# Layer norms in one token-major pass, with g and b applied at the evacuations and in later passes

### What does this kernel compute?

```python
def layer_norm(x, g, b):
    xf = x.astype(jnp.float32)
    mu = xf.mean(-1, keepdims=True)
    var = jnp.square(xf - mu).mean(-1, keepdims=True)
    return ((xf - mu) * lax.rsqrt(var + LN_EPS) * g + b)

for l in range(DEPTH):                       # DEPTH = 2, ALPHA = (2 * DEPTH) ** 0.25
    m = token_mixer(x, cos, sin, w_in[l], ...)
    x = layer_norm(ALPHA * x + m, ln1_g[l], ln1_b[l])
    f = moe_ffn(x, router_w[l], ..., exp_w1[l], exp_w3[l], exp_w2[l], ...)
    x = layer_norm(ALPHA * x + f, ln2_g[l], ln2_b[l])
```

### What was edited?

The norm becomes one `tensor_scalar` per token half, `(x - mean) * (1 / sd)`, without g and b. Where the turned x is evacuated from the banks, g and b are applied per partition from a small tile `lncol`; at a layer's start that goes through a new tile `xfull`, from which `xs_hi` and `xs_lo` are made, and the evacuations are shared by ScalarE and VectorE. The token-major `x_tok` gets its g and b in separate passes (`scale_shift`) later: after the norm of the mixer behind the evacuations, after the norm of the experts in the next layer's start, and at the end of the kernel. In the first layer the same code runs with g = 1 and b = 0, written by memsets. In the last expert group the down products and adds run in the order left halves, then right halves, and the left half's residual and statistics come before the right half's adds; TensorE begins a layer's first projection at the first pair of `xs_lo` instead of the second.

```diff
@@ sync
+                for row, (src, landed) in enumerate(((ln2_g, col2_in), (ln2_b, col2_in), (ln1_g, col1_in), (ln1_b, col1_in))):
+                    sp.dma_start(lncol[:, row], src[bass.ds(l, 1)].rearrange("l (q k) -> q (l k)", k=KD)).then_inc(landed.sem, 16)
...
-                sp.wait_ge(ln.sem, ln(l, 15))
+                sp.wait_ge(x_whole.sem, x_whole(l, 4))
@@ tensor
                 turn_x(l, xt_ps, 0)
-                pe.wait_ge(xs_lo_done.sem, xs_lo_done(l, 2))
-                wide(l, 0, 0, second=lambda: pe.wait_ge(xs_lo_done.sem, xs_lo_done(l, 4)))
+                wide(l, 0, 0, ready=lambda pair: pe.wait_ge(xs_lo_done.sem, xs_lo_done(l, pair + 1)))
...
                 down_half(11, 0)
+                down_half(11, 2)
                 pe.wait_ge(pick_t_done, 8 * b_last + 8)
                 down_half(11, 1)
-                down_half(11, 2)
                 pe.wait_ge(y_lo_done, 16 * b_last + 13)
                 add(0)
+                pe.wait_ge(y_lo_done, 16 * b_last + 14)
+                add(2).then_inc(added[0], 1)
                 down_half(11, 3)
-                for i in range(1, 4):
-                    pe.wait_ge(y_lo_done, 16 * b_last + 13 + i)
-                    mm = add(i)
-                    if i > 1:
-                        mm.then_inc(added[i - 2], 1)
+                pe.wait_ge(y_lo_done, 16 * b_last + 15)
+                add(1)
+                pe.wait_ge(y_lo_done, 16 * b_last + 16)
+                add(3).then_inc(added[1], 1)
@@ scalar
+            def affine_out(o, kk, row):
+                for k in range(2):
+                    g, b = (lncol[:, row + j, 2 * kk + k:2 * kk + k + 1] for j in range(2))
+                    ins = nc.scalar.activation(o[:, k], bank[4 + kk][:, k * S:(k + 1) * S], ACT.Identity, scale=g, bias=b)
+                return ins
...
-                for kk in range(4):
-                    act.wait_ge(xt_ps.sem, xt_ps(l, kk + 1))
-                    copy_hi(xs_hi[:, 2 * kk:2 * kk + 2].rearrange("p k s -> p (k s)"), bank[4 + kk][:, :]).then_inc(xs_hi_done.sem, 1)
+                x_full(1)
+                x_hi(0)
+                x_hi(1)
+                x_full(3)
+                x_hi(2)
+                x_hi(3)
@@ gpsimd
+            g.memset(lnp2[:, 0], 1.0).then_inc(ln2_in.sem, 16)
+            g.memset(lnp2[:, 1], 0.0).then_inc(ln2_in.sem, 16)
@@ vector
-            def norm(l, call, parts):
+            def norm(l, base, call, parts):
...
-                    v_.scalar_tensor_tensor(x_tok[:, t], x_tok[:, t], mv[:, t, 0:1], lnp[:, 0], ALU.subtract, ALU.mult).then_inc(ln.sem, 1)
...
-                    v_.scalar_tensor_tensor(x_tok[:, t], x_tok[:, t], sd[:, t:t + 1], lnp[:, 1], ALU.mult, ALU.add).then_inc(ln.sem, 1)
+                dve.wait_ge(ln_sd.sem, ln_sd(l, call + 1))
+                v_.reciprocal(sd[:], sd[:]).then_inc(ln.sem, 1)
...
+                    v_.tensor_scalar(x_tok[:, t], x_tok[:, t], mv[:, t, 0:1], sd[:, t:t + 1], ALU.subtract, ALU.mult).then_inc(ln.sem, 1)
+            def affine_out(o, kk, row):
+                for k in range(2):
+                    g, b = (lncol[:, row + j, 2 * kk + k:2 * kk + k + 1] for j in range(2))
+                    ins = v_.tensor_scalar(o[:, k], bank[4 + kk][:, k * S:(k + 1) * S], g, b, ALU.mult, ALU.add)
+                return ins
+            def scale_shift(l, signal, lnp, t):
+                v_.tensor_tensor(x_tok[:, t], x_tok[:, t], lnp[:, 0], ALU.mult).then_inc(signal.sem, 1)
+                dve.wait_ge(signal.sem, signal(l, 2 * t + 1))
+                v_.tensor_tensor(x_tok[:, t], x_tok[:, t], lnp[:, 1], ALU.add).then_inc(signal.sem, 1)
...
+                for kk in (0, 2):
+                    dve.wait_ge(xt_ps.sem, xt_ps(l, kk + 1))
+                    affine_out(xfull[:, kk], kk, 0).then_inc(full_dve.sem, 1)
...
                     v_.tensor_copy(mix[:, u], bank[u % 2][:, :]).then_inc(evac.sem, 1)
+                    if u == 0:
+                        dve.wait_ge(ln2_in.sem, ln2_in(l, 32))
+                        scale_shift(l, x2_whole, lnp2, 0)
+                    if u == 3:
+                        scale_shift(l, x2_whole, lnp2, 1)
...
+                scale_shift(l, x_whole, lnp1, 0)
                 dve.wait_ge(sig_t.sem, sig_t(l, 1))
                 dve.wait_ge(par_in.sem, par_in(l, 8 * 16))
                 v_.tensor_scalar(sc_t[N_E:2 * N_E, :], sc_t[0:N_E, :], rbl[0:N_E, 0:1], None, ALU.add).then_inc(biased_t.sem, 1)
+                scale_shift(l, x_whole, lnp1, 1)
...
+                for n, i in enumerate((0, 2, 1)):
+                    y_rest(4 * b_last + 3, i, n)
+                add_x(0)
+                spread(0, 0)
+                y_rest(4 * b_last + 3, 3, 3)
+                spread(0, 1)
+                add_x(1)
+                for t in range(T):
+                    spread(1, t)
+                norm(l, 17, 1, 2)
+            dve.wait_ge(ln2_in.sem, ln2_in(DEPTH, 32))
+            dve.wait_ge(ln.sem, ln(DEPTH, 0))
+            for t in range(T):
+                scale_shift(DEPTH, x2_whole, lnp2, t)
```

More of the change, by code:

```diff
@@ L150, in trunk @@
         eps = keep("eps", [2])
+        lncol = keep("lncol", [4, KD])
         scratch = keep("scratch", [1])
@@ L175, in trunk @@
         whole = at("whole", [S], F32, r1 + 6 * UNIT + 2 * S * 4)
-        lnp2 = at("lnp2", [2, D], F32, r1)
+        lnp2 = at("lnp2", [2, D], F32, r1 + 4 * UNIT)
         whi = at("whi", [RING, PB, CW], R32, slot_at[2])
@@ L191, in trunk @@
         merged = keep("merged", [4, 2 * S])
+        xfull = at("xfull", [4, 2, S], F32, place[0] - 2 * UNIT)
         recip_u = at("recip_u", [H, S], F32, place[0] - 2 * UNIT)
@@ L264, in trunk @@
         xt_ps, xs_hi_done, xs_lo_done = sig("xt_ps", 4), sig("xs_hi_done", 4), sig("xs_lo_done", 4)
-        small_in, ln_in, rw_in = sig("small_in", 48), sig("ln_in", 64), sig("rw_in", 16)
+        small_in, ln1_in, ln2_in, rw_in = sig("small_in", 48), sig("ln1_in", 32), sig("ln2_in", 32), sig("rw_in", 16)
+        col1_in, col2_in, x_whole, x2_whole = sig("col1_in", 32), sig("col2_in", 32, 2), sig("x_whole", 4), sig("x2_whole", 4)
+        full_dve, full_act = sig("full_dve", 2), sig("full_act", 2)
         conv_done = sig("conv_done", 16)
@@ L468, in wait_piece, with chunk_rows @@
                 pe.wait_ge(which.sem, which(l, a // 2 + 1 + (n // 2) * i))
-            def chunk_rows(l, c, nc_, a, n, i, b_hi, b_lo, to, first, last):
+            def chunk_rows(l, c, nc_, a, n, i, b_hi, b_lo, to, first, last, ready=None):
                 s = a % RING
@@ L475, in chunk_rows @@
                     for k in range(PB):
+                        if ready and m == 0 and k % 2 == 0:
+                            ready(k // 2)
                         mm = split3(to[:, m * S:(m + 1) * S], whi[:, s, k, m * P:(m + 1) * P], wlo[:, s, k, m * P:(m + 1) * P],
@@ L478, in chunk_rows, with wide @@
                 mm.then_inc(used.sem, 1)
-            def wide(l, c, a, n=0, i=0, cn=0, second=None):
+            def wide(l, c, a, n=0, i=0, cn=0, ready=None):
                 pe.wait_ge(evac.sem, evac(l, c - 1 + cn * i))
                 for half in range(2):
-                    if half and second:
-                        second()
                     chunk_rows(l, c, cn, a + half, n, i, xs_hi[:, half * PB:(half + 1) * PB],
-                               xs_lo[:, half * PB:(half + 1) * PB], bank[c % 2], half == 0, half == 1)
+                               xs_lo[:, half * PB:(half + 1) * PB], bank[c % 2], half == 0, half == 1,
+                               ready and (lambda pair: ready(2 * half + pair)))
             def tall(l, c, a, lhs_hi, lhs_lo, second=None):
@@ L507, in turn_x @@
                 for t in range(T):
-                    pe.wait_ge(ln.sem, ln(l, steps - 2 + 2 * t))
+                    pe.wait_ge(ln.sem, ln(l, steps - 1 + t))
                     pe.wait_ge(x_in[t], 16)
@@ L805, in _, with x_full, x_hi @@
                 hi_part(l, 0)
-                for kk in range(4):
+                act.wait_ge(col2_in.sem, col2_in(l, 0))
+                def x_full(kk):
                     act.wait_ge(xt_ps.sem, xt_ps(l, kk + 1))
-                    copy_hi(xs_hi[:, 2 * kk:2 * kk + 2].rearrange("p k s -> p (k s)"), bank[4 + kk][:, :]).then_inc(xs_hi_done.sem, 1)
+                    affine_out(xfull[:, kk], kk, 0).then_inc(full_act.sem, 1)
+                def x_hi(kk):
+                    done = (full_dve, full_act)[kk % 2]
+                    act.wait_ge(done.sem, done(l, kk // 2 + 1))
+                    copy_hi(xs_hi[:, 2 * kk:2 * kk + 2], xfull[:, kk]).then_inc(xs_hi_done.sem, 1)
+                x_full(1)
[4 more added lines that the diff above has]
+                x_hi(3)
                 for a in range(1, 10):
@@ L914, in _ @@
                 nc.scalar.activation(sd[:], mv[:, :, 1], ACT.Sqrt, bias=eps[:, 0:1]).then_inc(ln_sd.sem, 1)
-                act.wait_ge(ln.sem, ln(l, 15))
+                act.wait_ge(ln.sem, ln(l, 13))
```

(54 more changed lines are left out.)

20 lines of the change are left out of this document (10 added, 10 removed).

### What does the profiler show before the change?

The page is one execution under the profiler, slowest core; times in us unless marked ns, Lnnn a source line. Parts: engine busy times, 40 slices in busy tenths (PEclk is TensorE's granted clock), DMA queues, the critical chain, the costliest instruction groups (busy, mean ns, idle before and its releaser), DMA issues.

```text
span 1523.3 us, 22920 instructions
## 1 busy us (share of the span) xinstructions
PE 1464.6 (96%) x8730; PEld 960.7 (63%) x8730; DVE 644.2 (42%) x960; ACT 428.7 (28%) x612; POOL 263.9 (17%) x173
## 2 busy tenths in 40 slices
PE   7999998999999999999889999989999999999996
PEld 7899997554454454455389899975445445444543
DVE  5986544332223223223369774452223322322324
ACT  4366443021121112112154664421111211211211
POOL 4553441100000000000046434410000000000000
PEclk9999998999999999999989999989999999999998
DMA  9556765689999999999565557548899999999992
GB/s 295 178 163 223 243 225 207 264 352 421 420 423 421 422 423 421 422 421 421 213 224 180 196 179 258 198 193 331 366 421 421 422 422 422 422 421 423 421 421 103
DMA packets 135733, 495.96 MB, mean 326 GB/s; under 512 B 6128, under 2 KB 83304, under 8 KB 85992
## 3 DMA queue, kind: packets, MB, share of 16 engines
q1 hardware_dynamic: 135368, 494.03, 82.5%
q0 software_dynamic: 144, 0.79, 0.1%
q10 hardware_dynamic: 144, 0.13, 0.1%
HBM read 493.88 MB, written 1.05 MB: 325 GB/s over the span
## 4 chain that ended last, share of the span: by engine, by line
PE 87%; DVE 8%; issue 3%; ACT 2%; POOL 0%; DVEq 0%; ACTq 0%; POOLq 0%
PE bank L688 29%; PE bank L698 15%; PE bank L722 8%; PE bank L670 8%; PE bank L455 7%; PE bank L456 7%; PE bank L457 7%; PE bank L627 1%; PE bank L654 1%; PE bank L708 1%; DVE recip_u L1230 1%; PE bank L713 1%; DVE conv L1174 1%; DVE wlo L311 1%; DVE lam_t L1109 1%
## 5 line engine op out<-in xcount | busy, mean ns | idle before, releaser
L688 PE MATMUL bank<-weights,xg 128*64 128x512 f32 x2048 | 445.0, 592 | 0.0
L688 PEld LDWEIGHTS bank<-weights,xg 128*64 128x64 f32 x2048 | 146.9, 137 | 291.5 <-issue 291.2
L455 PE MATMUL bank<-xs_hi,wlo 128*128 128x256 f32 x768 | 224.6, 292 | 13.3 <-DVE wlo L311 7.5
L311 POOL TENSOR_TENSOR wlo<-raw,whi 128x1024 fp32r<-128x1024 f32 x72 | 181.4, 2520 | 283.3 <-ACT whi L787 282.1
L698 PE MATMUL bank<-weights,m_ht 128*64 128x512 f32 x1024 | 227.2, 595 | 0.7 <-ACT m_ht L938 0.7
L456 PE MATMUL bank<-xs_lo,whi 128*128 128x256 f32 x768 | 220.6, 287 | 0.0
L457 PE MATMUL bank<-xs_hi,whi 128*128 128x256 f32 x768 | 220.4, 287 | 0.0
L787 ACT ACTIVATE whi<-raw 128x1024 fp32r<-128x1024 f32 x144 | 150.3, 1057 | 176.1 <-PE bank L457 115.2
L1050 POOL TENSOR_TENSOR pick_w<-pick,weight 128x256 f32<-128x256 f32 x64 | 37.9, 614 | 857.8 <-PE bank L713 841.1
L1437 DVE TENSOR_TENSOR m_t<-bank,m_sg 128x256 f32<-128x256 f32 x64 | 27.2, 425 | 354.3 <-ACT m_sg L934 354.3
L1432 DVE SCALAR_TENSOR_TENSOR y_lo<-bank,slot_gate,y_hi 128x512 fp32r<-128x512 f32 x128 | 96.1, 751 | 166.7 <-ACT y_hi L942 166.7
(11 more groups left out here) (227 smaller groups left out, 1797.2 us busy)
## 6 DMA issues: line engine op xcount, KB each, us to landing
weights<-in_exp_w_dram SPq DMA_DIRECT2D x192, 2048.0 KB, 16.9
raw<-in_w_in_dram SPq DMA_DIRECT2D x104, 512.0 KB, 4.6
raw<-in_w_branch_dram SPq DMA_DIRECT2D x24, 512.0 KB, 3.6
raw<-in_w_out_dram SPq DMA_DIRECT2D x16, 512.0 KB, 3.5
shw<-in_sh_w_dram SPq DMA_DIRECT2D x6, 1024.0 KB, 5.0
lnp<-in_ln_g_dram SPq DMA_DIRECT2D x4, 512.0 KB, 5.3
lnp<-in_ln_b_dram SPq DMA_DIRECT2D x4, 512.0 KB, 6.3
x_tok<-in_x_dram SPq DMA_DIRECT2D x2, 512.0 KB, 6.3
```

Source lines behind the costliest of these rows:

```text
L311: vec.tensor_tensor(wlo[:, s], raw[:, s], whi[:, s].bitcast(F32), ALU.subtract).then_inc(which.sem, 1)
L455: nc.tensor.matmul(o, a_lo, b_hi, start=start, stop=False, skip_group_check=True)
L688: mm = nc.tensor.matmul(bank[UP_BANK[X]][64 * e:64 * e + 64, :], xg[:, k, (2 * X + e) * CAP:(2 * X + e + 1) * CAP], slots[n % SLOTS][:, :, ...
```

### How long did it take before?

| what | value |
| --- | --- |
| median of three runs | 1521.92 us |
| the profiled execution: its time, its span | 1525.14 us, 1523.3 us |
| TensorE matmul busy | 1464.6 us (96%) |
| VectorE busy | 644.2 us (42%) |
| ScalarE busy | 428.7 us (28%) |
| GpSimd busy | 263.9 us (17%) |
| chain that ended last: PE, DVE, issue, ACT | 87%, 8%, 3%, 2% |
| mean granted clock of TensorE | 0.983 |
| `y_lo` (DVE, 128x512), `y_hi` (ACT, 128x512), mean of one | 751 ns, 687 ns |

### What happened to the run time?

Change in run time: +0.18%.

| kernel | median of 20 runs | range |
| --- | --- | --- |
| before | 1524.7 us | 1520.86 to 1527.24 |
| changed | 1527.24 us | 1524.57 to 1529.82 |

The ratio is 1.0018, 95% interval 1.0012 to 1.0025: the change makes the kernel 2.7 us slower (0.0018 of 1524 us). Forecast were 1517 us and a range of 1511 to 1523 us, reckoned from 1521.92 us for the kernel before; over 20 runs that kernel takes 1524.7 us, so 2.8 of the 10.2 us between forecast and measurement lie in the starting point and the rest in the change.

A forecast was written before the change was run, and what follows sets the result against it. At the norms TensorE was taken to stand still until VectorE ends the wait. Terms -12.4 + 4.9 + 5.0 + 0.8 - 2.6 = -4.3 us, and a little for the clock, gave 1517 us, 8 in 10 between 1511 and 1523.

The forecast's parts named there:

- A norm with one pass is 3.1 us shorter: At each of four norms, square root, reciprocal and two passes take about 2.1 us, where the norm took 5.2 us.
- The mixer norm's saving reaches the experts, -5.9 us in two layers: After the mixer's norm: 3.1 us saved each time, with the new g and b passes falling into waits for TensorE.
- The second pair of passes at a layer's start lies on the chain, +5.0 us in two layers: At a layer's start the second g and b pair lies where waits run through VectorE: +2.5 us per layer.
- At a layer's start the detour over xfull is partly hidden: At a layer's start TensorE begins on the first pair instead of the second, hiding part of the detour: +0.5 us.
- The last group, -1.3 us twice: Last expert group: 2.5 us of add and statistics go under TensorE, last residual and add end about 1.2 us later.
- The end of the kernel, +4.9 - 3.1 = +1.8 us: After the last norm all four g and b passes stand on the end, +4.9 us, against 3.1 us saved.
- The strongest way to a slower kernel: At a layer's start the passes meet GpSimd's and the xfull detour delays the first weight pieces: 1526 us.

### Why was the prediction wrong?

The main cause of the outcome: giving the norm after the experts its g and b in other places costs 12 us, where 4 were forecast. With all tiles at the addresses of the kernel before, the whole change takes 1532.36 us (ratio 1.0053), and only its other half, the mixer norm and the last group, 1520.16 us (0.9974); the difference is 0.79%. The mixer's half gives 4.0 us back, where 8.5 were forecast, and the new tile's 128 bytes, which push the weight tiles, give 5.3 us more (1.0053 against 1.0018 for the kernel as measured), for which there was no term. So +12.0 - 4.0 - 5.3 makes the 2.7 us. Each of these ratios is known to about 0.0013, 2 us.

The forecast time also stood on 1521.92 us for the kernel before, the median of three runs; the 20 runs give 1524.7, by itself outside the range of 1511 to 1523.

Point by point:

- **A norm with one pass is 3.1 us shorter.** Right. From the aggregate of the variances to the last pass it went from 5.5 to 2.4 us; the two tensor_scalar passes take 1.54 us together. But TensorE did not get all of it: it used to turn the first token half while VectorE normalised the second, and now both halves are ready almost at once. After the mixer its transposes started 3.2 and 5.7 us after the aggregate, eight each; now all sixteen start at 1.8 us and take 3.5. So the router starts 5.4 us after the aggregate instead of 7.6, 2.2 us earlier.
- **The mixer norm's saving reaches the experts, -5.9 us in two layers.** Wrong, and it was assumed without a look; with the last group's share taken off, the mixer's half measured about -2.3. Between the norm and the first expert group TensorE waits a second time, for the routing. That gap grew from 1.45 to 2.10 us, the granted clock over the last part of the shared expert's matmuls in layer 0 was 0.50, 1.2 GHz, instead of 1.00, and this part took 6.16 us instead of 3.67 (in layer 1 6.20 instead of 5.30). From aggregate to first expert group it was 41.9 us before and 41.9 after. Four matmuls put into that gap, whose result nothing reads, made the changed kernel 4.1 us faster and the kernel before 0.6, which shows that the clock had kept most of it. The gap's length alone does not make the fall: with the mixer norm and the last group changed alone and the tiles at their old places the gap was 2.1 us in both layers, and the shorter norm showed 3.3 us in the layer where the clock stayed up and 0.2 us where it fell. What decides between the two is open.
- **Routing.** Why the gap grew, only read from the trace: VectorE's comparisons stand beside GpSimd's `xs_lo` and go on when that ends. It ended 0.6 us earlier than before, though the scores came 1.4 us earlier, since ScalarE's second `xs_hi` now waits 1.05 us for the last pass with g and b.
- **The second pair of passes at a layer's start lies on the chain, +5.0 us in two layers.** The mechanism was right and the size somewhat low. With all passes at a layer's start left out the kernel took 6.9 us less; 4.2 of them stand where the second pair lies, whose two passes took 3.1 us and not 2.4.
- **"At a layer's start the detour over xfull is partly hidden", +0.5 us.** This is the step that failed most, together with the booking of the shorter norm there. At the old places the detour, the later start, the end and the shorter norm come to +5.2 us together, where the terms gave -6.2 + 4.9 + 0.5 = -0.8. In layer 0 the first residual came 3.9 us later (15.56 against 11.66). Of this 2.9 go back to two memsets on GpSimd, for which there was no term: beside them a VectorE instruction of 0.29 us took 2.02, and the next one, so delayed, met GpSimd's first `wlo` and took 2.35 instead of 0.35. With the memsets moved to VectorE the residual came at 12.64 us and the whole kernel took about 1.5 us less; the 1.0 us left is the detour. In layer 1 the first residual came 8.8 us after the aggregate instead of 7.3, in spite of a norm that is 3.1 us shorter: 4.6 us lost. By the trace this is ScalarE, whose table load began 4.28 us after its square root instead of 2.51, and which then had a weight piece and `xfull` ahead of the first `xs_hi`. It had 0.73 us to spare before, which the prediction never looked up, and with a wait of 2.51 us as before only an estimated 0.3 us of the shorter norm would have come through. That ScalarE ends this chain is read from the traces alone, and the longer wait cannot be the detour's alone: it was 3.94 us also with the experts' norm and the layer's start as before, where it delayed the first residual by 0.2 us only.
- **The last group, -1.3 us twice.** Right in kind, 0.9 us measured in every kernel that had it: the right half's last add waits for the last residual.
- **The end of the kernel, +4.9 - 3.1 = +1.8 us.** Right: from the aggregate to the last instruction 5.52 us before, 7.37 after.
- **No term for the places of the tiles.** The 48 matmuls of each gates chunk on `xs_hi` and `xs_lo` start 120.0 ns apart in the kernel before and 118.8 in the changed one; with the tile moved behind all others they take 120.0 again and the kernel 5.3 us more (1.0053 against 1.0018). Without this luck the change would have been 8 us slower.
- **The strongest way to a slower kernel** was told as a collision of VectorE with GpSimd and delayed weight pieces, 1526 us. The time is close, the reasons are only partly those: a collision at the kernel's start is there, but it was the memsets that began it, and 1526 us is met only because the places of the tiles gave 5.3 us back.

### What carries over to other kernels?

Before a saving at a sync point is booked, follow every engine to the next wait: here ScalarE had only 0.73 us of slack at a layer's turn, and behind the mixer norm a second wait of TensorE came with a lower clock that ate the gain. When a stretch that a change does not touch gets faster or slower with the engine busy throughout, compare a kernel that has the same tile addresses before explaining anything; an unused tile of 64 bytes in the kernel before was worth 10 us here, more than any term of the change. An undo experiment that adds or removes a tile in the middle of the memory tests two things at once.

### What did the runs show of the hardware?

- **Float32r matmuls depend on where their operands lie.** 256 columns, granted clock 1.00, no gap: 120.0 ns from start to start with the tiles behind `scratch` at their old places, 113.5 to 113.8 with all of them 64 bytes further, 118.8 at 128, 117.9 at 192; the stationary tiles (the weights' parts `whi` and `wlo`) moved and the moving ones (`xs_hi`, `xs_lo`) did not. Where both moved, 119.2 to 120.1. Why is open; every run moved all tiles behind `scratch` together, and none the moving tiles alone. The Trainium skill, "TensorE: Matmul & The Clock Gate", section "Wait — 56ns, not 53.3ns?", puts back-to-back matmuls at the columns by 2.4 GHz and some 2.5 ns, which would be an estimate of 109.2 ns for 256 columns; the best row here is 113.5, and the measurement decides.
- **A memset on GpSimd holds back VectorE.** Beside two memsets of 128x1024 (0.97 us each) a tensor_scalar of 128x256 on VectorE took 2.02 us, which took 0.29 before; the next, beside GpSimd's `wlo` of 2.35 us, took 2.35 instead of 0.35. The Trainium skill, "SBUF — State Buffer", section "Who interferes with whom", says that VectorE and GpSimd share one pair of ports and that it is an exclusive lock; the trace agrees, 2.02 us against 0.29.
- **A short gap of TensorE can cost more than its length, and the same gap does not always cost the same.** In the changed kernel the last shared part took 6.16 and 6.20 us after gaps of 2.10 and 2.09 us, and 3.67 in both layers when the gap was filled down to 0.37 us. But with the mixer norm and the last group alone a gap of 2.08 us was followed by 3.67 us and one of 2.10 by 5.36, and in the kernel before a gap of 1.45 us by 3.67 in layer 0 and 5.30 in layer 1.
- **ScalarE stood 2.51 us before and 4.28 us after the change between the last instruction of one loop iteration and the first of the next, with nothing to wait for in the profile.** With all tiles at their old places it was 5.64 us for the whole change and 3.94 for the mixer norm and the last group alone, one trace each. Packets of the instruction queues fall into both stretches (2 from 760.8 to 763.2 us before, 5 from 761.4 to 765.6 after); whether ScalarE waits for them no run tested. What sets it is open.
